# Splitting the gated embedding's weights one stage earlier, with their low halves on GpSimd

## The chip, the cores and the metric

The kernel runs on one core of one Trainium2 chip. The metric is the device time of one execution in microseconds. Before the change it is 3943.43 us, the median of three runs (3941.0 to 3948.16).

## What is computed

One encoder layer over 1280 tokens (1024 + 256) of width 1024: a token mixer, a layer norm that gives `h`, a channel mixer that looks up experts by product keys, a gated embedding, and a second layer norm. The change touches the gated embedding and the two routing steps beside it:

```python
# channel mixer, routing: for each of 8 heads two sets of 128 keys
qh = (xb @ w_pq).reshape(t, 8, 2, 128)
s = jnp.einsum('thpc,hpkc->thpk', qh, peer_keys)
s_top, i_top = lax.top_k(s, 16)
cand = s_top[:, :, 0, :, None] + s_top[:, :, 1, None, :]
best, pos = lax.top_k(cand.reshape(t, 8, 256), 16)
g = jax.nn.softmax(best, axis=-1)
...
# gated embedding, added to the channel mixer's output
ple = jax.nn.sigmoid(h @ w_pg) * (p @ w_pe)      # w_pg 1024x1024, w_pe 256x1024
return layer_norm(ALPHA * h + ffn + ple, ln2_g, ln2_b)
```

Products that need more than half precision are made of two f16 halves: a value (a weight times 64) is rounded to f16 (the high half), what is left is the low half, and three matmuls (high by high, high by low, low by high) are summed (`hi_lo`, line 126).

## The kernel before

The kernel is a row of stages, each a function with its own block of instructions for each engine, semaphores between the engines, and a barrier of all engines at its end. There is no planner: each engine runs its instructions in the order in which they are written, and waits where a `wait_ge` stands.

`best_keys` (line 1205, from about 1027 to 1298 us) takes the 16 half heads one after the other; one of them is called a turn here. For each, SP loads 128 x 1152 f32 of `w_route` (the query weights and the keys) into one of two slots; ScalarE makes the high halves of both (`split_w`, `split_k`), VectorE the low ones; TensorE makes the queries (`project_half`); ScalarE copies them from PSUM and makes their high half (`queries`), GpSimd their low half (line 1356, its only work in this stage); TensorE makes the scores of the half head before (`score`), ScalarE copies them (`scores`), and VectorE finds the 16 best of 128 for each token (`top`: two rounds of maximum and index searches, a copy of the values, line 1329, and of the indices, line 1330). The loops run over pairs of half heads. ScalarE's order in a turn is `queries`, `split_w`, `split_k`, `scores`; VectorE's is `split_w`, `split_k`, `top`.

`best_pairs` (line 1405, to about 1520 us) goes over ten tiles of 128 tokens. Before them it loads the ten 128 x 1024 blocks of `w_ple` (eight of `w_pg`, two of `w_pe`) through a ring of three slots, which lie in buffers that the tiles use later (`names`, and the pair of `hits` and `iota`); ScalarE makes the high halves (line 1489), VectorE the low ones (`w_low`, line 1532). The embedding input `p` goes the same way (lines 1480, 1492, 1615), behind the first loads and the first four high halves. VectorE's ten `w_low` are written between the steps of its first tile (lines 1609 to 1625). TensorE begins with `pe.wait_ge(w_lo_ok, KW)`: no product before the last low half.

In a tile VectorE adds the pairs of best scores (`sums`), finds the best 16 of them (`first_places`, `next_sums`, `next_places`), turns places into columns (`columns`, which also gives the differences for the softmax), and in `picks` compares places with a staircase (`hits`, line 1584), sums the exponentials (line 1586) and multiplies hits by names (line 1589). ScalarE expands the names (line 1502), and then waits for TensorE's gate product, applies the sigmoid (line 1509) and the exponential (line 1511). TensorE makes the gate product `h @ w_pg`, turns the tile before, and makes `p @ w_pe`. VectorE's `gating` multiplies the two; GpSimd adds the result to the accumulator (line 1655).

Of the kernel before, what the change touches and what calls it, by code (L numbers as in the profile page):

```python
# [38 lines left out]
D = 1024  # L39
# [1165 lines left out]
def best_keys(nc, A, R):  # L1205


    with ExitStack() as c:
# [13 lines left out]
        flat_s = ps_s[:].rearrange("p a b -> p (a b)")  # L1222
        w_in = [sem("k_w_in0"), sem("k_w_in1")]
# [5 lines left out]
        @block.sync  # L1229
        def _(sp):  # L1230
            for m in range(2):
                sp.dma_start(w_st[:, m], A["w_route"][m]).then_inc(w_in[m], 16)
            with sp.Fori(1, HP // 2) as i:
                for s in range(2):
                    sp.wait_ge(w_lo_ok, 2 * i + s - 1)
                    sp.wait_ge(k_lo_ok, 2 * i + s - 1)
                    sp.dma_start(w_st[:, s], A["w_route"][2 * i + s]).then_inc(w_in[s], 16)


        @block.scalar  # L1240
        def _(act):
# [110 lines left out]
        @block.gpsimd  # L1352
        def _(pool):
            def queries(m, s):
                pool.wait_ge(q_hi_ok, m + 1)
                pool.tensor_tensor(q_lo[:, s], q[:, s], q_hi[:, s], ALU.subtract).then_inc(q_lo_ok, 1)
            queries(0, 0)
            queries(1, 1)
            with pool.Fori(1, HP // 2) as i:
                queries(2 * i, 0)  # L1360
                queries(2 * i + 1, 1)

# [34 lines left out]

WIDTHS = (16, 8, 8, 8, 4, 4, 4, 4) + (1,) * 8
# [6 lines left out]
def best_pairs(nc, A, R):  # L1405

    with ExitStack() as c:
# [3 lines left out]
        KW = KO + KP  # L1411
        RING = 3
# [14 lines left out]
        w_hi, w_lo = sb("b_w_hi", [P, KW, D], f16), sb("b_w_lo", [P, KW, D], f16)  # L1427
# [3 lines left out]
        in_names = names[:].rearrange("p a n -> p (a n)").bitcast(f32).rearrange("p (s d) -> p s d", d=D)  # L1431
        in_pair = pair[:].rearrange("p s a n -> p (s a n)").bitcast(f32)
        p_st = in_pair[:, 0:KP * NT].rearrange("p (k t) -> p k t", k=KP)
        w_st = [in_names[:, 0], in_names[:, 1], in_pair[:, KP * NT:KP * NT + D]]
# [6 lines left out]
        w_in = [sem(f"b_w_in{r}") for r in range(RING)]  # L1441
        p_in, w_hi_ok, w_lo_ok, p_hi_ok, p_lo_ok, g_mm, e_mm, sig, prod, added = [sem("b_" + n) for n in
            "p_in w_hi_ok w_lo_ok p_hi_ok p_lo_ok g_mm e_mm sig prod added".split()]
# [22 lines left out]
        def is_first(t):  # L1466
            return isinstance(t, int) and t == 0
# [5 lines left out]
        @block.sync  # L1473
        def _(sp):
            for k in range(KW):
                if k >= RING:
                    sp.wait_ge(w_lo_ok, k - RING + 1)
                sp.dma_start(w_st[k % RING], A["w_ple"][k]).then_inc(w_in[k % RING], 16)
                if k == RING - 1:
                    sp.dma_start(p_st, A["p_t"]).then_inc(p_in, 16)  # L1480
                    sp.dma_start(ident[:], A["ident"]).then_inc(consts, 16)
                    sp.dma_start(steps[:].rearrange("p s a -> p (s a)"),
                                 A["stairs"].rearrange("(a n) -> a n", a=1).to_broadcast([P, 2 * TOPK])).then_inc(consts, 16)

        @block.scalar
        def _(act):
            for k in range(KW):
                act.wait_ge(w_in[k % RING], 16 * (k // RING + 1))
                act.activation(w_hi[:, k], w_st[k % RING], ACT.Copy, scale=WSCALE).then_inc(w_hi_ok, 1)
                if k == 3:  # L1490
                    act.wait_ge(p_in, 16)
                    act.activation(p_hi[:], p_st, ACT.Copy).then_inc(p_hi_ok, 1)
            act.wait_ge(jump_ok, 2)
            act.wait_ge(w_lo_ok, KW)
# [27 lines left out]
        def _(dve):  # L1522
# [86 lines left out]
            w_low(0)  # L1609
            w_low(1)  # L1610
            sums(0)
            w_low(2)
            w_low(3)
# [3 lines left out]
            w_low(4)  # L1617
            w_low(5)
            next_sums(0)
            w_low(6)  # L1620
            next_places(0)
            w_low(7)
            columns(0)
            w_low(8)
            w_low(9)
            dve.wait_ge(w_lo_ok, KW)
# [32 lines left out]
        def _(pe):  # L1659
            pe.wait_ge(w_lo_ok, KW)  # L1660
            pe.wait_ge(p_lo_ok, 1)
            pe.wait_ge(consts, consts_all)

            def product(t, out, hi, lo, k0, n_k):
                for k in range(n_k):
                    cols = bass.ds(t * P, P)
                    lhs = hi[:, k, cols], lo[:, k, cols]
                    for half in range(2):
                        n = slice(half * 512, (half + 1) * 512)
                        last = hi_lo(pe, out[:, n], *lhs, w_hi[:, k0 + k, n], w_lo[:, k0 + k, n],  # L1670
                                     k == 0, k == n_k - 1)
# [558 lines left out]
def build(nc, A, outs):  # L2230
    R = Buffers(nc)
    with R.stack:
# [30 lines left out]
        with ExitStack() as tail:  # L2263
# [8 lines left out]
            with ExitStack() as routing:  # L2272
# [3 lines left out]
                with ExitStack() as tops:  # L2276
                    R.top_v = tops.enter_context(nc.sbuf_tensor("top_v", [P, HP, TT, TOPK], f32))
# [47 lines left out]
def _layout(x):  # L2325
# [26 lines left out]
    L["w_ple"] = np.concatenate([a["w_pg"][0].reshape(KO, P, D), a["w_pe"][0].reshape(PLE // P, P, D)], 0)  # L2352
# [22 lines left out]
```

## Time and profile before

| | us |
|---|---|
| median of three runs | 3943.43 |
| the profiled execution: its span | 3940.0 |
| busy, whole span: TensorE / VectorE / ScalarE / GpSimd | 3465.3 / 3008.8 / 1501.9 / 869.9 |
| the key stage | 1027 to 1298 |
| the pair stage | 1299 to 1520 |

The page gives the profiled execution as its span, from the first instruction to the last; no time outside it is shown. The two stages are an eighth of the span; the rest of it is not touched by the change. Engine names in the rows: PE is TensorE, DVE VectorE, ACT ScalarE, POOL GpSimd, SP the engine that issues DMAs here; L1532 is line 1532 of the kernel. PEclk is the clock granted to TensorE as a share of its upper level. Idle time stands in brackets before an instruction, with what ended it.

### The profile page before, as it was taken

What the parts mean: (1) busy time and instruction counts of PE and PEld (TensorE: products, weight loads), DVE (VectorE), ACT (ScalarE), POOL (GpSimd) and SP (SyncE); (2) the same over time, 40 slices, a digit from 0 to 9 for tenths busy, and PEclk for the clock granted to TensorE, in tenths of its full rate; (3) what the DMA queues carried; (4) which work ended last, traced back from release to release, by engine and by line L of the source; (5) the groups of instructions that cost most, each with busy time, mean ns of one, the idle gap of its engine ahead of it and who ended that gap; (6) DMA issues with size and microseconds to landing.
All of it is one profiled execution on the core that took longest, in us unless ns stands there. A gap on an engine that the chain in (4) does not pass through costs nothing.

```text
span 3940.0 us, 59042 instructions
## 1 busy us (share of the span) xinstructions
PE 3465.3 (88%) x19562; PEld 1930.4 (49%) x19562; DVE 3008.8 (76%) x5573; ACT 1501.9 (38%) x2654; POOL 869.9 (22%) x943
## 2 busy tenths in 40 slices
PE   7986679988899486875999999999999999999995
PEld 3545435544465244763454545454545555454543
DVE  3445335545599798995888988888888898888888
ACT  3742334433233343443333333333333333333342
POOL 1210012220011010001233333333332233333333
PEclk9986689999899796557999999999999999999998
DMA  7750268772110103667989989998989898989885
GB/s 263 281 214 14 106 240 273 271 240 100 60 42 24 68 1 100 196 195 283 346 332 356 346 344 346 350 353 342 349 343 363 341 365 334 363 339 361 342 343 192
DMA packets 284839, 996.94 MB, mean 253 GB/s; under 512 B 21008, under 2 KB 124240, under 8 KB 217552
## 3 DMA queue, kind: packets, MB, share of 16 engines
q0 software_dynamic: 110592, 671.14, 45.4%
q1 hardware_dynamic: 174160, 324.66, 22.7%
q8 instruction: 52, 0.85, 0.1%
q14 instruction: 35, 0.29, 0.0%
HBM read 860.45 MB, written 135.27 MB: 253 GB/s over the span
## 4 chain that ended last, share of the span: by engine, by line
PE 22%; DMA 13%; DVE 13%; issue 6%; ACT 1%; DVEq 0%; POOL 0%; POOLq 0%; SPq 0%; ACTq 0%
DMA x_rows<-in_peer_uv,x_index 12%; DVE acc L2055 6%; PE x_ps_a L2196 4%; PE x_ps_a L2191 4%; PE x_ps_a L2192 4%; PE x_ps_v L128 3%; PE x_ps_v L130 3%; PE x_ps_v L129 3%; DVE x_rows L2079 3%; DVE acc L2061 1%; DVE x_w L2092 1%; DVE x_w_lo L2098 1%; DMA x_gate_st<-gate_scratch 1%; ACT x_w L1998 0%; ACT x_w_hi L2004 0%
## 5 line engine op out<-in xcount | busy, mean ns | idle before, releaser
L1950 POOL DMA_INDIRECT x_rows<-in_peer_uv,x_index x512 | 577.5, 1128 | 1082.6 <-DVE acc L2055 947.3
L2055 DVE SCALAR_TENSOR_TENSOR acc<-x_rows,x_share,acc 128x1024 f32<-128x1024 f32 x512 | 655.3, 1280 | 0.0
L128 PE MATMUL x_ps_v<-x_v,x_w_hi 128*128 128x512 f16 x1536 | 588.4, 383 | 74.2 <-DVE acc L2061 74.2
L2191 PE MATMUL x_ps_a<-h_hi,x_u_hi 128*128 128x256 f16 (+1 forms) x2048 | 621.2, 327 | 23.5 <-ACT x_u_hi L1966 16.0
L2192 PE MATMUL x_ps_a<-h_lo,x_u_hi 128*128 128x256 f16 (+1 forms) x2048 | 621.0, 327 | 0.0
L130 PE MATMUL x_ps_v<-x_v,x_w_lo 128*128 128x512 f16 x1536 | 587.7, 383 | 0.0
L129 PE MATMUL x_ps_v<-x_v,x_w_hi 128*128 128x512 f16 x1536 | 587.6, 383 | 0.0
L1986 ACT ACTIVATE x_dots<-x_dots 128x1 f32<-128x1 f32 x512 | 103.6, 202 | 968.6 <-DVE x_dots L2079 968.6
L2079 DVE CUSTOM_DVE_ANT_0 x_rows<-h_lo,x_rows 128x1024 f32<-128x1024 f32 x256 | 312.4, 1220 | 86.4 <-DMA x_rows<-in_peer_uv,x_index 85.9
L2196 PE MATMUL x_ps_a<-h_hi,x_u_lo 128*128 128x256 f16 (+1 forms) x2048 | 375.5, 326 | 0.0
L2079 DVE CUSTOM_DVE_ANT_0 x_rows<-h_hi,x_rows 128x1024 f32<-128x1024 f32 x256 | 312.5, 1221 | 22.6 <-DMA x_rows<-in_peer_uv,x_index 21.7
L128 PEld LDWEIGHTS x_ps_v<-x_v,x_w_hi 128*128 128x128 f16 x1536 | 151.4, 99 | 268.0 <-DVE acc L2061 90.4
L2191 PEld LDWEIGHTS x_ps_a<-h_hi,x_u_hi 128*128 128x128 f16 x2048 | 200.9, 98 | 161.7 <-ACT x_u_hi L1966 16.2
L2192 PEld LDWEIGHTS x_ps_a<-h_lo,x_u_hi 128*128 128x128 f16 x2048 | 200.9, 98 | 136.4 <-issue 0.8
L2196 PEld LDWEIGHTS x_ps_a<-h_hi,x_u_lo 128*128 128x128 f16 x2048 | 200.8, 98 | 132.9
L1803 PE MATMUL g_ps<-g_hot_g,g_hot_j 128*128 128x128 f16 x768 | 195.0, 306 | 61.0 <-DVE g_hot_g L1788 61.0
L2092 DVE TENSOR_TENSOR x_w<-x_w,x_gate 128x512 f32<-128x512 f32 (+1 forms) x256 | 141.8, 554 | 133.0 <-ACT x_w L1998 132.0
L130 PEld LDWEIGHTS x_ps_v<-x_v,x_w_lo 128*128 128x128 f16 x1536 | 151.5, 99 | 185.0 <-issue 6.7
L129 PEld LDWEIGHTS x_ps_v<-x_v,x_w_hi 128*128 128x128 f16 x1536 | 151.5, 99 | 177.3 <-issue 6.2
L2061 DVE SCALAR_TENSOR_TENSOR acc<-x_ps_v,acc 128x1024 f32<-128x1024 f32 x192 | 233.6, 1217 | 0.0
L1948 POOL COPY x_index<-expert 128x4 uint32 (+1 forms) x128 | 64.1, 500 | 638.4 <-DVE acc L2055 361.7
L1975 ACT ACTIVATE x_gate<-x_gate_st 128x1024 f32<-128x1024 f32 x96 | 200.0, 2083 | 10.4 <-DMA x_gate_st<-gate_scratch 7.3
(332 smaller groups left out, 6585.8 us busy)
## 6 DMA issues: line engine op xcount, KB each, us to landing
x_u_st<-in_peer_u_t SPq DMA_DIRECT2D x128, 512.0 KB, 7.1
x_v<-v_scratch SPq DMA_DIRECT2D x128, 512.0 KB, 9.0
gate_scratch<-g_out SPq DMA_DIRECT2D x24, 2048.0 KB, 8.7
x_gate_st<-gate_scratch SPq DMA_DIRECT2D x96, 512.0 KB, 6.7
m_v_st<-in_peer_v POOLq DMA_DIRECT2D x72, 512.0 KB, 5.6
v_scratch<-m_v_out POOLq DMA_DIRECT2D x72, 512.0 KB, 4.4
p_v_st<-in_peer_v POOLq DMA_DIRECT2D x46, 512.0 KB, 8.7
v_scratch<-p_v_out POOLq DMA_DIRECT2D x46, 512.0 KB, 7.0
```

Source lines behind the costliest of these rows:

```text
L128: pe.matmul(out, lhs_hi, rhs_hi, start=first, stop=False)
L129: pe.matmul(out, lhs_hi, rhs_lo, start=False, stop=False)
L130: return pe.matmul(out, lhs_lo, rhs_hi, start=False, stop=last)
L1803: pe.matmul(ps[:, q % 4, u], hot_j[:, s, :, t], hot_g[:, s, 0, :, t], start=True, stop=False)
L1950: pool.indirect_dma_start(rows[:, m % RING], None, uv_all, bass.IndirectOffsetOnAxis(ap=index[:, tile % 2, m % PER_TILE:m % PER_TILE + 1], ...
L1975: act.activation(gate[:, :, t0:t0 + PIECE], gate_st[:].rearrange("p t e -> p e t"), ACT.Copy).then_inc(gate_ok, 1)
L2055: dve.scalar_tensor_tensor(R.acc[:, DT + tile], rows[:, r, D:2 * D], share[:, s:s + 1], R.acc[:, DT + tile], ALU.mult, ALU.add).then_inc(v ...
L2061: dve.scalar_tensor_tensor(R.acc[:, t], ps_v[:, slot], 1 / (VSCALE * GSCALE), R.acc[:, t], ALU.mult, ALU.add).then_inc(added, 1)
L2079: dve.tensor_tensor_reduce(out=rows[:, k % RING, 0:D].rearrange("p (k c) -> p k c", k=KO), in0=h_rows(R, tile), in1=rows[:, k % RING, 0:D] ...
L2191: pe.matmul(out, u_hi[:, e, ko], R.h_hi[:, ko, t], start=ko == 0, stop=False)
L2192: pe.matmul(out, u_hi[:, e, ko], R.h_lo[:, ko, t], start=False, stop=False)
L2196: last = pe.matmul(out, u_lo[:, e, ko], R.h_hi[:, ko, t], start=False, stop=ko == KO - 1)
```

## The change

The split of `w_ple` moves from `best_pairs` into `best_keys`. `w_ple` is laid out as 20 rows of 128 x 512, two in a row for each old block. Two buffers that outlive the key stage, `R.ple_hi` and `R.ple_lo`, take the halves. Staging goes through three slots: the still unused `R.expert` and `R.soft`, and one new buffer.

SP issues the first two rows behind the first two route loads, and then three rows behind the route loads of each of six loop turns (each loop turn is two half heads). ScalarE makes two things of a row: the high half, and the scaled row in place; it has three rows in each loop turn, ahead of the first scores, behind them, and ahead of the second scores. GpSimd subtracts one from the other; VectorE has no part in it. In `best_pairs` all loads, high halves and low halves of the weights go, SP's first load is `p_t`, ScalarE's first work is p's high half, and TensorE starts with the first gate product; its waits for p's low half and for the constants come after that product.

```diff
@@ best_keys, SP
+            for n in range(PLE_EARLY):
+                sp.dma_start(ple_st[n], A["w_ple"][n]).then_inc(ple_in[n], 16)
+            def turn(i, rows, first=False):
                 for s in range(2):
                     sp.wait_ge(w_lo_ok, 2 * i + s - 1)
                     sp.wait_ge(k_lo_ok, 2 * i + s - 1)
                     sp.dma_start(w_st[:, s], A["w_route"][2 * i + s]).then_inc(w_in[s], 16)
+                for r in range(rows):
+                    n, slot, _ = ple_row(i, r)
+                    if not first or r:
+                        sp.wait_ge(ple_lo_ok, n - 2)
+                    sp.dma_start(ple_st[slot], A["w_ple"][n]).then_inc(ple_in[slot], 16)
@@ best_keys, ScalarE
+            def ple_part(n, slot, nth):
+                act.wait_ge(ple_in[slot], 16 * nth)
+                act.activation(R.ple_hi[:, n], ple_st[slot], ACT.Copy, scale=WSCALE).then_inc(ple_hi_ok, 1)
+                act.activation(ple_st[slot], ple_st[slot], ACT.Copy, scale=WSCALE).then_inc(ple_st_ok, 1)
...
             scores(0, 0, True)
+            for n in range(PLE_EARLY):
+                ple_part(n, n, 1)
             with act.Fori(1, HP // 2 - 1) as i:
                 queries(2 * i, 0)
                 split_w(2 * i + 2, 0, 16 * i + 32)
                 split_k(2 * i + 1, 1, 16 * i + 16)
+                ple_part(*ple_row(i, 0))
                 scores(2 * i - 1, 1)
+                ple_part(*ple_row(i, 1))
                 queries(2 * i + 1, 1)
                 split_w(2 * i + 3, 1, 16 * i + 32)
                 split_k(2 * i + 2, 0, 16 * i + 32)
+                ple_part(*ple_row(i, 2))
                 scores(2 * i, 0)
@@ best_keys, GpSimd
+            def ple_part(n, slot, _nth):
+                pool.wait_ge(ple_hi_ok, n + 1)
+                pool.wait_ge(ple_st_ok, n + 1)
+                pool.tensor_tensor(R.ple_lo[:, n], ple_st[slot], R.ple_hi[:, n], ALU.subtract).then_inc(ple_lo_ok, 1)
...
+            with pool.Fori(1, HP // 2 - 1) as i:
                 queries(2 * i, 0)
+                ple_part(*ple_row(i, 0))
+                ple_part(*ple_row(i, 1))
                 queries(2 * i + 1, 1)
+                ple_part(*ple_row(i, 2))
+            queries(HP - 2, 0)
+            queries(HP - 1, 1)
@@ best_pairs, SP and ScalarE
-            for k in range(KW):
-                if k >= RING:
-                    sp.wait_ge(w_lo_ok, k - RING + 1)
-                sp.dma_start(w_st[k % RING], A["w_ple"][k]).then_inc(w_in[k % RING], 16)
...
+            sp.dma_start(p_st, A["p_t"]).then_inc(p_in, 16)
...
-            for k in range(KW):
-                act.wait_ge(w_in[k % RING], 16 * (k // RING + 1))
-                act.activation(w_hi[:, k], w_st[k % RING], ACT.Copy, scale=WSCALE).then_inc(w_hi_ok, 1)
...
+            act.wait_ge(p_in, 16)
+            act.activation(p_hi[:], p_st, ACT.Copy).then_inc(p_hi_ok, 1)
             act.wait_ge(jump_ok, 2)
-            act.wait_ge(w_lo_ok, KW)
@@ best_pairs, VectorE: w_low and its ten calls go
-            def w_low(k):
-                dve.wait_ge(w_hi_ok, k + 1)
-                dve.scalar_tensor_tensor(w_lo[:, k], w_st[k % RING], WSCALE, w_hi[:, k], ALU.mult,
-                                         ALU.subtract).then_inc(w_lo_ok, 1)
...
-            dve.wait_ge(w_lo_ok, KW)
@@ best_pairs, TensorE
-            pe.wait_ge(w_lo_ok, KW)
-            pe.wait_ge(p_lo_ok, 1)
-            pe.wait_ge(consts, consts_all)
...
                 product(t, ps_g[:, s], R.h_hi, R.h_lo, 0, KO).then_inc(g_mm, 1)
-                if not is_first(t):
+                if is_first(t):
+                    pe.wait_ge(p_lo_ok, 1)
+                    pe.wait_ge(consts, consts_all)
+                else:
                     turned(t - 1, 1 - s)
                     pe.wait_ge(prod, t)
```


## Rows read from the trace of the kernel before

**Rows 1.** Busy time by stretch; columns: stretch, length, engines, granted clock, DMA share, GB/s.

```profile
1093.44:1108.10 14.66, 14.66 (x105) 8.73 (x102) 14.21 (x85) 5.12 (x8) 2.62 (x1) 1.00 0.12 40
1298.20:1333.00 34.80, 0.00 (x0) 0.00 (x1) 26.22 (x91) 12.57 (x11) 0.00 (x0) 0.50 0.55 191
1333.00:1350.00 17.00, 17.00 (x72) 7.40 (x73) 5.45 (x6) 7.61 (x6) 0.00 (x0) 0.90 0.00 0
1350.00:1520.00 170.00, 139.72 (x856) 71.97 (x854) 151.51 (x752) 72.96 (x72) 23.52 (x10) 0.95 0.00 1
```

**Rows 2.** Waits, 1299 to 1520: who waited for whom, us in total, times, longest.

```profile
PE b_ps_g L128 <- DVE b_w_lo L1532: 57.7, 1, 57.7
...
DVE b_den L1586 <- ACT b_ex L1511: 11.4, 1, 11.4
...
DVE b_s_g L1578 <- DVE b_best L1544: 2.6, 9, 0.6
```

**Rows 3.** Timeline of VectorE, 1297 to 1350: start, duration, instruction, [idle before it, releaser].

```profile
1297.81 0.24 DVE L1329 COPY top_v<-k_val 128x160 f32<-128x160 f32 x1
...
1299.25 1.68 DVE L1607 TENSOR_TENSOR b_jump<-top_i 128x2400 f16<-128x2400 f16 x1
...
1314.55 2.82 DVE L1615 TENSOR_TENSOR b_p_lo<-b_hits_iota,b_p_hi 128x2560 f16<-128x2560 f32 x1 [1.00 <-ACT b_p_hi L1492]
...
1320.60 1.23 DVE L1532 SCALAR_TENSOR_TENSOR b_w_lo<-b_names,b_w_hi 128x1024 f16<-128x1024 f32 x1
1321.74 1.22 DVE L1532 SCALAR_TENSOR_TENSOR b_w_lo<-b_hits_iota,b_w_hi 128x1024 f16<-128x1024 f32 x1
...
1335.58 2.29 DVE L1584 TENSOR_TENSOR b_hits_iota<-b_place,b_hits_iota 128x4096 f16<-128x4096 f16 x1
1349.28 0.29 DVE L1586 TENSOR_REDUCE b_den<-b_ex 128x8 f32<-128x128 f32 x1 [11.41 <-ACT b_ex L1511]
1349.67 2.29 DVE L1589 TENSOR_TENSOR b_hits_iota<-b_hits_iota,b_names 128x4096 f16<-128x4096 f16 x1
```

**Rows 4.** Timeline of ScalarE, 1312 to 1346.

```profile
1312.20 2.32 ACT L1492 ACTIVATE b_p_hi<-b_hits_iota 128x2560 f16<-128x2560 f32 x1
...
1333.04 3.71 ACT L1502 ACTIVATE b_names<-b_jump 128x2048 f16<-128x2048 f16 x2 [2.12 <-DVE b_w_lo L1532]
1345.24 1.28 ACT L1509 ACT_TABLE_LOAD   x1 [8.49 <-PE b_ps_g L130]
```

**Rows 5.** DMA issues, 1298 to 1335: count, size of one, median us to landing.

```profile
b_names<-in_w_ple SPq DMA_DIRECT2D x7, 512.0 KB, 4.5
...
b_hits_iota<-in_p_t SPq DMA_DIRECT2D x1, 1280.0 KB, 7.9
```

**Rows 6.** Timeline of ScalarE in one turn of the key stage.

```profile
1109.26 1.22 ACT L1269 ACTIVATE k_sc<-k_ps_s 128x1280 f32<-128x1280 f32 x1
1113.37 0.60 ACT L1260 ACTIVATE k_q<-k_ps 128x512 f32<-128x512 f32 x1 [2.90 <-PE k_ps L130]
```

**Rows 7.** Timeline of GpSimd, key stage; last the view of line 1655: min/median/max ns.

```profile
1051.34 2.61 POOL L1356 TENSOR_TENSOR k_q_lo<-k_q,k_q_hi 128x1280 f16<-128x1280 f32 x1 [169.25 <-ACT k_q_hi L1263]
...
1108.28 2.62 POOL L1356 TENSOR_TENSOR k_q_lo<-k_q,k_q_hi 128x1280 f16<-128x1280 f32 x1 [12.03 <-ACT k_q_hi L1263]
...
1269.48 2.61 POOL L1356 TENSOR_TENSOR k_q_lo<-k_q,k_q_hi 128x1280 f16<-128x1280 f32 x1 [12.04 <-ACT k_q_hi L1263]
...
L1655 POOL TENSOR_TENSOR acc<-acc,b_s_g x10: 2344/2352/2360, 1356.1 to 1516.3; 128x1024 f32<-128x1024 f32 x6, 128x1024 f32 x4
```

**Rows 8.** Timeline of VectorE in the key stage: copies and low halves.

```profile
1052.24 2.80 DVE L1301 SCALAR_TENSOR_TENSOR k_w_lo<-k_w_st,k_w_hi 128x1024 f16<-128x1024 f32 x1 [17.20 <-ACT k_w_hi L1246]
...
1110.29 0.71 DVE L1329 COPY top_v<-k_val 128x160 f32 x1
...
1111.07 1.21 DVE L1301 SCALAR_TENSOR_TENSOR k_w_lo<-k_w_st,k_w_hi 128x1024 f16<-128x1024 f32 x1
...
1270.24 1.95 DVE L1329 COPY top_v<-k_val 128x160 f32<-128x160 f32 x1
```

More of the change, by code:

```diff
@@ L1222, in best_keys, with ple_row @@
         flat_s = ps_s[:].rearrange("p a b -> p (a b)")
+        ple_extra = sb("k_ple_st", [P, D // 2], f32)
+        ple_st = [R.expert[:].rearrange("p a b -> p (a b)").bitcast(f32), R.soft[:].rearrange("p a b -> p (a b)"),
+                  ple_extra[:]]
+        ple_in = [sem(f"k_ple_in{r}") for r in range(3)]
+        ple_hi_ok, ple_st_ok, ple_lo_ok = sem("k_ple_hi_ok"), sem("k_ple_st_ok"), sem("k_ple_lo_ok")
+        PLE_EARLY, PLE_EACH = 2, 3
+        PLE_ROUNDS = (PLE_ROWS - PLE_EARLY) // PLE_EACH
+        assert PLE_EARLY + PLE_EACH * PLE_ROUNDS == PLE_ROWS and PLE_ROUNDS == HP // 2 - 2
+        def ple_row(i, r):
+            return PLE_EACH * i + (PLE_EARLY - PLE_EACH + r), (PLE_EARLY + r) % 3, i + (PLE_EARLY - PLE_EACH + r) // 3
         w_in = [sem("k_w_in0"), sem("k_w_in1")]
@@ L1232, in _ @@
                 sp.dma_start(w_st[:, m], A["w_route"][m]).then_inc(w_in[m], 16)
-            with sp.Fori(1, HP // 2) as i:
+            for n in range(PLE_EARLY):
+                sp.dma_start(ple_st[n], A["w_ple"][n]).then_inc(ple_in[n], 16)
+            def turn(i, rows, first=False):
                 for s in range(2):
@@ L1237, in _ @@
                     sp.dma_start(w_st[:, s], A["w_route"][2 * i + s]).then_inc(w_in[s], 16)
+                for r in range(rows):
[3 more added lines that the diff above has]
+                    sp.dma_start(ple_st[slot], A["w_ple"][n]).then_inc(ple_in[slot], 16)
+            turn(1, PLE_EACH, True)
+            with sp.Fori(2, HP // 2 - 1) as i:
+                turn(i, PLE_EACH)
+            turn(HP // 2 - 1, 0)
         @block.scalar
@@ L1356, in queries @@
                 pool.tensor_tensor(q_lo[:, s], q[:, s], q_hi[:, s], ALU.subtract).then_inc(q_lo_ok, 1)
+            def ple_part(n, slot, _nth):
+                pool.wait_ge(ple_hi_ok, n + 1)
+                pool.wait_ge(ple_st_ok, n + 1)
+                pool.tensor_tensor(R.ple_lo[:, n], ple_st[slot], R.ple_hi[:, n], ALU.subtract).then_inc(ple_lo_ok, 1)
             queries(0, 0)
             queries(1, 1)
-            with pool.Fori(1, HP // 2) as i:
+            for n in range(PLE_EARLY):
+                ple_part(n, n, 1)
+            with pool.Fori(1, HP // 2 - 1) as i:
                 queries(2 * i, 0)
+                ple_part(*ple_row(i, 0))
+                ple_part(*ple_row(i, 1))
                 queries(2 * i + 1, 1)
+                ple_part(*ple_row(i, 2))
+            queries(HP - 2, 0)
+            queries(HP - 1, 1)
         @block.tensor
@@ L1395, in _ @@
             score(HP - 1, 1)
+PLE_ROWS = 2 * (D + PLE) // P
 WIDTHS = (16, 8, 8, 8, 4, 4, 4, 4) + (1,) * 8
@@ L1410, in best_pairs @@
         KP = PLE // P
-        KW = KO + KP
-        RING = 3
         ident, unit = sb("b_ident", [P, P], f32), sb("b_unit", [P, 2, P], f16)
@@ L1440, in best_pairs @@
         jump_ok, names_ok, picked = sem("b_jump_ok"), sem("b_names_ok"), sem("b_picked")
-        w_in = [sem(f"b_w_in{r}") for r in range(RING)]
-        p_in, w_hi_ok, w_lo_ok, p_hi_ok, p_lo_ok, g_mm, e_mm, sig, prod, added = [sem("b_" + n) for n in
-            "p_in w_hi_ok w_lo_ok p_hi_ok p_lo_ok g_mm e_mm sig prod added".split()]
+        p_in, p_hi_ok, p_lo_ok, g_mm, e_mm, sig, prod, added = [sem("b_" + n) for n in
+            "p_in p_hi_ok p_lo_ok g_mm e_mm sig prod added".split()]
         LINKS = 11
@@ L1474, in _ @@
         def _(sp):
[L1475 to L1483 removed]
+            sp.dma_start(p_st, A["p_t"]).then_inc(p_in, 16)
+            sp.dma_start(ident[:], A["ident"]).then_inc(consts, 16)
+            sp.dma_start(steps[:].rearrange("p s a -> p (s a)"),
+                         A["stairs"].rearrange("(a n) -> a n", a=1).to_broadcast([P, 2 * TOPK])).then_inc(consts, 16)
         @block.scalar
         def _(act):
[L1487 to L1492 removed]
+            act.wait_ge(p_in, 16)
+            act.activation(p_hi[:], p_st, ACT.Copy).then_inc(p_hi_ok, 1)
             act.wait_ge(jump_ok, 2)
[L1494 removed]
             def tile(t, s):
@@ L1668, in product @@
                     for half in range(2):
-                        n = slice(half * 512, (half + 1) * 512)
-                        last = hi_lo(pe, out[:, n], *lhs, w_hi[:, k0 + k, n], w_lo[:, k0 + k, n],
-                                     k == 0, k == n_k - 1)
+                        n, row = slice(half * 512, (half + 1) * 512), 2 * (k0 + k) + half
+                        last = hi_lo(pe, out[:, n], *lhs, R.ple_hi[:, row], R.ple_lo[:, row], k == 0, k == n_k - 1)
                 return last
@@ L2276, in build @@
                 with ExitStack() as tops:
+                    R.ple_hi = tops.enter_context(nc.sbuf_tensor("ple_hi", [P, PLE_ROWS, D // 2], f16))
+                    R.ple_lo = tops.enter_context(nc.sbuf_tensor("ple_lo", [P, PLE_ROWS, D // 2], f16))
                     R.top_v = tops.enter_context(nc.sbuf_tensor("top_v", [P, HP, TT, TOPK], f32))
@@ L2351, in _layout @@
     L["w_o"] = a["w_o"][0].reshape(KO, P, D)
-    L["w_ple"] = np.concatenate([a["w_pg"][0].reshape(KO, P, D), a["w_pe"][0].reshape(PLE // P, P, D)], 0)
+    w_ple = np.concatenate([a["w_pg"][0].reshape(KO, P, D), a["w_pe"][0].reshape(PLE // P, P, D)], 0)
+    L["w_ple"] = np.ascontiguousarray(w_ple.reshape(-1, P, 2, D // 2).transpose(0, 2, 1, 3).reshape(-1, P, D // 2))
     keys = a["peer_keys"][0].reshape(HP, NKEYS, HALF).transpose(0, 2, 1)
```

13 lines of the change are left out of this document (removed).

## The prediction

> **What bounds the kernel now.** I read the profile from the outside in: first the busy time of the engines by stretch, to see which engine sets the pace of each stage around the change; then the list of waits of the pair stage; then its timeline on VectorE and on ScalarE; then the DMA list; and last the same engines inside the key stage, where the work is put.
>
> The stretches say that the two stages have different bounds [rows 1]. One turn of the key stage (one half head) lasts 14.66 us, and TensorE is busy for 14.66 of them; VectorE has 14.21, ScalarE 5.12, GpSimd 2.62. TensorE sets the pace and VectorE follows 0.45 us behind it. Then from 1298.2 to 1333.0 TensorE does nothing at all while VectorE has 26.22 of 34.8; from 1333 to 1350 it is the other way round, TensorE full and VectorE at 5.45 of 17; and from 1350 to 1520 VectorE has 151.5 of 170, TensorE 139.7.
>
> The waits name the two holes [rows 2]: TensorE stood 57.7 us until the last low half of the embedding's weights was there, and VectorE stood 11.4 us, once, for ScalarE's exponential. After that VectorE's largest sum of waits is 2.6 us over 9 tiles, so the ten pair tiles are one chain of VectorE work, and what ends earlier ahead of it ends the stage earlier.
>
> **The change part by part.** All times are of the profiled execution, whose span is 3940.0; the page shows nothing of it outside the span, and the median of the timed runs, 3943.4, lies 3.4 above. I take the sum off both alike.
>
> (a) Before the pair tiles. VectorE's chain of the first tile, as it runs now [rows 3]: the key stage's last copy at 1297.81, the jumps at 1299.25, p's low half at 1314.55, the first hits at 1335.58, and the product of hits and names at 1349.67. Ten low halves of 128x1024 lie in it; two in a row start 1.14 apart (1320.60, 1321.74), six of them stand between p's low half and the hits. All ten go.
>
> What is then late is p itself. Its high half was made at 1312.20 only because four weights stood ahead of it on ScalarE and three loads ahead of it on the queue [rows 4]. Now its load is the stage's first, issued at about 1299.0. Its 1280 KB landed after 7.9 us with 1536 KB ahead of it; a 512 KB load took 4.5 [rows 5]. Those are my two ends; on the line between them by bytes in the queue (512 to 2816 KB) 1280 KB alone take 5.6. So p lands at 1304.6, its high half (2.32) ends at 1306.9, and p's low half starts at 1307.0, not 1314.55: **7.6 us**. Jumps and sums, done by about 1303, don't hold it.
>
> From p's low half to the hits it is 21.03 now; without six low halves (6 x 1.14 = 6.8) 14.2. The hits start at 1321.2: another **6.8 us**.
>
> (b) VectorE's wait of 11.41 us before the sum of the exponentials [rows 3]. It came about because TensorE began the first gate product only at 1333; ScalarE's first table load for the sigmoid began at 1345.24, after 8.49 us of waiting for that product [rows 4]. In the changed kernel TensorE waits for nothing at the stage's start, so the same product runs from about 1299 to 1311 (12.2 us, slow first matmuls included: TensorE had been idle before both starts). ScalarE makes p's high half until 1306.9, the names (3.71) until 1310.6, the sigmoid with its table load (1.28 and 1.02) until 1313.5. The exponential then waits for VectorE's differences, which come some 9 us after p's low half, at 1316; with its table load it is over by 1317.7, and VectorE asks for it at 1323.5. The whole wait goes: **11.4 us**, with 5.8 to spare. [...]
>
> After that the chain is the old one, from the product of hits and names on: 7.6 + 6.8 + 11.4 = **25.8 us** earlier. With the two ends of p's landing it is 26.9 and 23.5. TensorE doesn't take over: after the second gate product (some 13 us after 1311) it is ready at 1324 or 1325, before the names are picked at 1326.
>
> (c) What the key stage gets. ScalarE: 20 rows of two 128x512 copies. A copy of that size from PSUM took 0.60 [rows 6]; two are about 1.1. In a turn the row ahead of the scores delays their evacuation from 1109.26 to 1110.4, its end to 1111.6, while VectorE takes the scores up at 1112.4, behind its low half of 1111.07 (1.21) and a small one [rows 8]: cover 0.8 us. The row behind the scores falls into ScalarE's 2.90 us of waiting for TensorE before 1113.37. TensorE's next need of these scores' bank is one turn later. Cost nothing; were the cover gone, 20 x 1.1 = 22 us at most.
>
> GpSimd: 20 subtractions of 128x512. No row shows one. In proportion to the 2.62 of 128x1280 it is 1.05; on the line through 2.62 at 1280 and 2.35 at 1024 columns [rows 7] it is 1.8. I take 1.2, half of the 1024 row. GpSimd's own time is free: it is idle for 12 of the 14.66 us [rows 1], and the rows come ahead of the next query's subtraction. What is not free is VectorE: the copy of the top values at 1110.29 took 0.71 and the one at 1270.24 1.95, where 0.24 is its length [rows 3, 8], and both end 0.1 us after GpSimd's subtraction does (1108.28 + 2.62 = 1110.90; 1269.48 + 2.61 = 1272.09) [rows 7]; the weights' low half at 1052.24 took 2.80 and not 1.21, its own length after GpSimd's end at 1051.34 + 2.61. So VectorE's one group of copies and low halves in a turn (1.9 us) waits for GpSimd when they meet, and now GpSimd has up to two more rows behind the query.
>
> [...] If each of the 20 rows stopped VectorE for its length and VectorE set the pace, that would be 24 us by 1.2 each, and nothing would be left of the gain; that is rival A.
>
> Why I cost it at nothing: VectorE doesn't set the pace. It waits 0.47 us in each turn for GpSimd, whose time comes from TensorE. If it is pushed behind one or both rows it runs up to 2.5 us (3.7 at 1.8 a row) later in the turn, stays there, and gains 0.45 back in each turn. Its low half of the weights is read by TensorE a whole turn after it can be made, with some 10 us of cover. And the last rows are done in the turn of 1240; the copy at 1270.24 stood 1.7 us for GpSimd, which swallows what is left of the lag. So the stage ends at 1298.2 as before, or at most 0.9 later.
>
> SP: route loads now stand behind weight loads that wait for GpSimd. A route load that was issued as soon as VectorE's key low half was done waits for the row of the same turn, about 1 us more. Behind the low halves of 1111.07 it is issued at 1112.3 and lands, at 4.5 for a load [rows 5], at 1116.8; ScalarE splits it in the next turn, some 1.3 us ahead of that turn's scores at 1109.26 + 14.66, so at 1122.6: about 6 us of cover. The two early loads come after the first two route loads. Nothing.
>
> **The rivals.**
>
> A. The exclusion is paid in full, and VectorE sets the pace of the key stage. For it: VectorE has no idle time there, and TensorE's lead is 0.45 us. Against it: TensorE's 14.66 of 14.66, the same in every turn. At 1.2 us a row, 24 less 12 x 0.45 of slack: loss 18.6, net 7.2 faster, 3936. At 1.8 a row and no slack: loss 36, net 10 **slower**, 3954. It turns from faster to slower at 25.8 / 20 = 1.3 us a row, and measurably slower (over 7.9) at 1.7.
>
> B. The SP queue closes a loop: a route load waits for a weight load's slot, this for GpSimd, this for ScalarE's copies, these for TensorE's turn, and TensorE for the route load. It decides when a route load lands over 6 us later than I have it; each us beyond costs up to 12 turns x 1 us. At 3 us beyond, 36 lost: 3954. Against it: the slots are freed a turn ahead.
>
> C. The exponential stays late, as ScalarE or TensorE doesn't move as far as I say, and only the first two terms come: 14.4 faster, 3929. Against it: 5.8 us to spare.
>
> **How the numbers follow.** 3943.4 - 25.8 = 3917.6 for the forecast, chance 0.85 with its neighbours from 3911 to 3925 (landing of p 23.5 to 26.9, key stage up to 0.9, clock up to 3.5, and 3 us for the spread of the runs shown). C 0.06, A 0.06 (0.04 of it within the bound, 0.01 on either side), B 0.03 (0.02 slower). I count as measurable what is over 0.2%, 7.9 us. Faster: 0.85 + 0.06 + 0.01 = 0.92; within 0.2%: 0.04 + 0.01 = 0.05; slower: 0.01 + 0.02 = 0.03. Range 3909 to 3928: it takes in most of the forecast and leaves out A, B and the far side of C.
>
> **What would show it.** Right: the key stage's last copy stays at about 1298; TensorE's first gate product starts within 2 us of the stage's start; VectorE's wait for the exponential is gone; the product of hits and names of the first tile starts about 1324; the stretch from there to the stage's end is as long as before. Wrong: a key stage that ends more than 2 us later (VectorE's copies and low halves stretched by more than the lag they can make up: A; TensorE waiting for the weights' low half or a route load: B); p landing after 1307; a rest of the 11.4 us (C); new waits for TensorE or ScalarE in the later tiles.

## The result, and the profile after

The changed kernel takes 3977.53 us (median of four runs, 3971.66 to 3983.73) against 3945.80 us (3941.0 to 3957.1): the ratio is 1.008, with an interval of 1.0055 to 1.0105. It is slower by some 32 us, where 25.8 us faster was forecast. The profiled spans, 3975.8 after and 3940.0 before, say the same.

I read the stages in the order of the prediction, and begin with VectorE's timeline after, 1294 to 1322 (start, duration, instruction, idle before it and what ended it), the answer to [rows 3]:

```profile
1294.89 0.24 DVE L1367 CAST top_i<-k_idx 128x160 f16<-128x160 uint32 x1
...
1305.03 2.83 DVE L1641 TENSOR_TENSOR b_p_lo<-b_hits_iota,b_p_hi 128x2560 f16<-128x2560 f32 x1 [5.12 <-ACT b_p_hi L1528]
...
1319.19 2.29 DVE L1614 TENSOR_TENSOR b_hits_iota<-b_place,b_hits_iota 128x4096 f16<-128x4096 f16 x1
1321.40 0.28 DVE L1616 TENSOR_REDUCE b_den<-b_ex 128x8 f32<-128x128 f32 x1
1321.79 2.29 DVE L1619 TENSOR_TENSOR b_hits_iota<-b_hits_iota,b_names 128x4096 f16<-128x4096 f16 x1
```

The ten low halves of 1.2 us are gone, and so is the 11.41 us of waiting ahead of the sum of the exponentials: that row has no bracket now. From the last cast of the key stage (1297.97 before, 1294.89 here) to the product of hits and names it was 51.70 us and is 26.90: **24.8 us gained**. On ScalarE [rows 4] the order is the forecast one, and p's landing, among the DMA issues of 1295 to 1335 [rows 5], is the one size that is off:

```profile
1302.66 2.34 ACT L1528 ACTIVATE b_p_hi<-b_hits_iota 128x2560 f16<-128x2560 f32 x1 [29.35 <-DMA b_hits_iota<-in_p_t]
1304.91 3.69 ACT L1537 ACTIVATE b_names<-b_jump 128x2048 f16<-128x2048 f16 x2
1308.62 1.28 ACT L1544 ACT_TABLE_LOAD   x1
...
1314.38 0.31 ACT L1546 ACTIVATE b_ex<-b_ex 128x128 f32<-128x128 f32 x1 [2.15 <-DVE b_ex L1594]
```

```profile
b_hits_iota<-in_p_t SPq DMA_DIRECT2D x1, 1280.0 KB, 6.7
```

TensorE begins the first gate product at 1296.01, with the stage; the wait of 57.7 us for the last low half [rows 2] is not there any more. What TensorE stands before it now, 24.0 us, ends with the barrier ahead of the stage.

The key stage pays nothing. From the first high half of the route weights to the last cast it was 266.83 us (1031.14 to 1297.97 in the profile before, which reached that stage 3.2 us later) and is 266.99 (1027.90 to 1294.89). The 3.2 us are not the change's: the profiles of all runs reach this stage somewhere between 1027 and 1033. One turn of it after, busy time by engine as in [rows 1]:

```profile
1093.44:1108.10 14.66, 14.66 (x104) 8.72 (x102) 14.21 (x90) 6.16 (x10) 3.75 (x3) 1.00 0.20 59
```

ScalarE has 1.0 us more and GpSimd 1.1, VectorE and TensorE what they had. GpSimd's new rows took 1.16 to 1.36 us on average, by slot (groups by line and shape, key stage, after; busy us, mean ns, idle before):

```profile
L1398 POOL TENSOR_TENSOR ple_lo<-expert,ple_hi 128x512 f32 x6 | 8.2, 1360 | 4.6 <-ACT expert L1302 4.6
...
L1398 POOL TENSOR_TENSOR ple_lo<-soft,ple_hi 128x512 f32 x6 | 6.9, 1156 | 0.0
```

So the gain of the two stages came. The copies of the dense gates that follow show it handed on, and where it stops (first and last start of tile g_out, before and then after):

```profile
L1817 ACT ACTIVATE g_out<-g_ps x192: 597/599/606, 1529.8 to 1785.0; 128x512 f32<-128x512 f32 x192
```

```profile
L1835 ACT ACTIVATE g_out<-g_ps x192: 597/599/607, 1501.1 to 1756.3; 128x512 f32<-128x512 f32 x192
```

Both are 28.7 us earlier (24.8 of it from the pair stage's start, 3.2 from ahead of the key stage, less its 0.2; the other 0.8 came between the first tile's product and the first copy). But from 1785.0 to the end of the span it was 2155.0 us, and from 1756.3 it is 2219.5: the last stage, the loop over the experts, **lost 64.5 us**, and no line of the diff is in it. These rows of the two pages (instruction queue: packets, MB, share; costliest groups: busy us, mean ns, idle before) show what changed there, before first:

```profile
q14 instruction: 35, 0.29, 0.0%
...
L128 PE MATMUL x_ps_v<-x_v,x_w_hi 128*128 128x512 f16 x1536 | 588.4, 383 | 74.2 <-DVE acc L2061 74.2
...
L2092 DVE TENSOR_TENSOR x_w<-x_w,x_gate 128x512 f32<-128x512 f32 (+1 forms) x256 | 141.8, 554 | 133.0 <-ACT x_w L1998 132.0
...
L1975 ACT ACTIVATE x_gate<-x_gate_st 128x1024 f32<-128x1024 f32 x96 | 200.0, 2083 | 10.4 <-DMA x_gate_st<-gate_scratch 7.3
```

```profile
q14 instruction: 106, 0.87, 0.1%
...
L128 PE MATMUL x_ps_v<-x_v,x_w_hi 128*128 128x512 f16 x1536 | 597.1, 389 | 120.1 <-DVE acc L2079 119.5
...
L2110 DVE TENSOR_TENSOR x_w<-x_w,x_gate 128x512 f32<-128x512 f32 (+1 forms) x256 | 142.2, 556 | 179.7 <-ACT x_w L2016 178.6
...
L1993 ACT ACTIVATE x_gate<-x_gate_st 128x1024 f32<-128x1024 f32 x96 | 198.6, 2069 | 82.4 <-issue 76.3
```

Read from the bottom up: ScalarE stands 76.3 us for "issue", that is for nothing that the profile shows, ahead of its first instruction of a turn; VectorE stands 47 us longer for ScalarE's x_w, TensorE 45 us longer for VectorE's sum. And one instruction queue carries 71 packets more, 8.2 KB each (0.87 MB in 106). ScalarE's timeline at two turns of the loop, after and then before:

```profile
2131.72 2.04 ACT L1993 ACTIVATE x_gate<-x_gate_st 128x1024 f32<-128x1024 f32 x1 [5.96 <-issue]
...
2263.89 2.04 ACT L1993 ACTIVATE x_gate<-x_gate_st 128x1024 f32<-128x1024 f32 x1 [4.44 <-issue]
```

```profile
2149.47 2.09 ACT L1975 ACTIVATE x_gate<-x_gate_st 128x1024 f32<-128x1024 f32 x1 [0.20 <-issue]
...
2277.69 2.10 ACT L1975 ACTIVATE x_gate<-x_gate_st 128x1024 f32<-128x1024 f32 x1 [0.21 <-issue]
```

The stall comes once a turn, where the loop jumps back; 14 jumps in all, so 4.6 us of the 64.5 each. The DMA view of 2020 to 3840 counts the queue's packets inside the loop, after and then before:

```profile
q14 instruction: 66, 0.54, 0.1%
```

```profile
q14 instruction: 1, 0.01, 0.0%
```

So packets of an instruction queue come anew in every turn. In the changed kernel two fall into each of the 14 stalls (2125 to 2132 and 2257 to 2264 have two each) and three into each stretch from one late start to the next stall (2132 to 2257): five a turn. In the kernel before there is none from 2018 to 3828. That the queue is ScalarE's is borne out below, where 128 instructions more on ScalarE add one packet to it: 105 in before_3, 106 in before_131, 107 in before_259, with 52 on the other instruction queue, q8, in all three. No profile shows how many instructions a packet holds; some 128 is my estimate from these three runs. I counted ScalarE's instructions in the compiled program, a count that no profile shows: 1417 instead of 1414. The change takes its splits out of the pair stage and puts waits and copies into the key stage, three more in sum, and the experts' loop, some 267 instructions, begins 3 places further back. The profiles alone, with the experiments below, put the changed kernel's loop between places 1 and 6: 3 more instructions leave it costly, 16 more free it.

### The profile page after: what moved, and what is told of

Its sections match the earlier page's. It is cut to its first block and busy times, and to the rows that moved or that the text cites. A ratio compares the mean times of both kernels' runs of the same rounds, so it can differ in the third digit from the quotient of the medians.

```text
span 3975.8 us, 59193 instructions
## 1 busy us (share of the span) xinstructions
PE 3484.9 (88%) x19562; PEld 1932.5 (49%) x19562; DVE 2997.7 (75%) x5563; ACT 1507.4 (38%) x2684; POOL 925.6 (23%) x963
## 5 line engine op out<-in xcount | busy, mean ns | idle before, releaser
L1968 POOL DMA_INDIRECT x_rows<-in_peer_uv,x_index x512 | 600.1, 1172 | 1139.1 <-DVE acc L2073 1001.6
L128 PE MATMUL x_ps_v<-x_v,x_w_hi 128*128 128x512 f16 x1536 | 597.1, 389 | 120.1 <-DVE acc L2079 119.5
L129 PE MATMUL x_ps_v<-x_v,x_w_hi 128*128 128x512 f16 x1536 | 595.6, 388 | 0.0
L1993 ACT ACTIVATE x_gate<-x_gate_st 128x1024 f32<-128x1024 f32 x96 | 198.6, 2069 | 82.4 <-issue 76.3
L1966 POOL COPY x_index<-expert 128x4 uint32 (+1 forms) x128 | 73.1, 571 | 614.1 <-DVE acc L2073 338.0
```

The source lines that it names most:

```text
L128: pe.matmul(out, lhs_hi, rhs_hi, start=first, stop=False)
L129: pe.matmul(out, lhs_hi, rhs_lo, start=False, stop=False)
L1968: pool.indirect_dma_start(rows[:, m % RING], None, uv_all, bass.IndirectOffsetOnAxis(ap=index[:, tile % 2, m % PER_TILE:m % PER_TILE + 1], ...
L1993: act.activation(gate[:, :, t0:t0 + PIECE], gate_st[:].rearrange("p t e -> p e t"), ACT.Copy).then_inc(gate_ok, 1)
```

## Experiments: the place of ScalarE's loop

The theory: it is the place alone that costs. The rival: something of the changed work itself (its queue traffic, its memory) slows the experts. The edit puts N waits, each satisfied long before, on ScalarE ahead of that loop; nothing is left out:

```diff
             gates(0, 2, None)
+            for _ in range(N):
+                wait_apart(act, u_in[0], 16)
             groups(act, group)
```

First 16 and 3 more, on either kernel:

> The changed kernel with 16 more ScalarE instructions (waits that are already satisfied) ahead of the loop of the last stage, nothing else. Theory 1, code place: the change made ScalarE's program 3 instructions longer ahead of the last stage's loop, and at that place the loop's code is fetched anew at each jump back (66 instruction packets in the loop against 1 before; 76.3 us of ScalarE's waits are put down to issue). 16 instructions further on it stays resident again: about 3977 - 62 = 3915 us, the waits put down to issue at about 3 us, the packets of the instruction queue at about 35. Theory 2, data or time: the last stage is slower as it starts 28 us earlier, or from other SBUF places or DMA phases: 3977 us as the changed kernel, 76 us of issue.

> The kernel before with 3 more ScalarE instructions ahead of the loop of the last stage, so that this loop stands where it stands in the changed kernel; the rest is untouched. Theory 1, code place: 3944 + 65 = about 4009 us, about 76 us of ScalarE's waits in the last stage put down to issue, some 66 instruction packets in the loop. Theory 2, data or time: 3944 us, as before.

> The kernel before with 16 more ScalarE instructions at the same place: a control of the instructions added. Theory 1, code place: past the bad places, 3944 us within 3 us. If added instructions cost by themselves, or any shift is bad: 16 of them as much as 3 or more, 4009 us.

> The changed kernel with 3 more ScalarE instructions at the same place, 6 further on than in the kernel before. [...] If it were the added instructions that heal and not the place, it would lie between 3915 and 3977. Theory 2, data or time: 3977 us.

Then single steps:

> The kernel before with 1 satisfied wait of ScalarE more ahead of the last loop. The loop's jump back stands one instruction on. With code place as the cause the loop turns slow at some step between 0 and 3: either 3945 us with one instruction packet in the loop, or about 4007 us with some 66; nothing in between in the packets. A cause that grows with the number of instructions: about 20 us more.

> The kernel before with 2 satisfied waits of ScalarE more ahead of the last loop. As for one: either 3945 or about 4007 us, and if one is slow, two are. A cause that grows with the number of instructions: about 40 us more.

Measured (place: instructions behind the loop's place in the kernel before; ratio to the kernel before on the same chip; packets of that queue in the whole run; the waits of x_gate for "issue" between 2030 and 3860, a window that holds 13 of the 14 jumps in before_2, before_3, the change and after_3 and all 14 in the other costly runs):

| run | place | us | ratio (interval) | packets | issue, us |
|---|---|---|---|---|---|
| before_1 | 1 | 4009.01 | 1.018 (1.0152–1.0211) | 105 | 79.9 |
| before_2 | 2 | 4005.33 | 1.017 (1.0142–1.0201) | 105 | 72.2 |
| before_3 | 3 | 4007.84 | 1.014 (1.0124–1.0160) | 105 | 72.5 |
| the change | 3 | 3977.53 | 1.008 (1.0055–1.0105) | 106 | 71.0 |
| after_3 | 6 | 3995.30 | 1.011 (1.0091–1.0128) | 106 | 71.0 |
| before_8 | 8 | 4042.94 | 1.026 (1.0230–1.0290) | 105 | 118.1 |
| before_10 | 10 | 3940.93 | 1.000 (0.9988–1.0014) | 35 | 2.8 |
| before_14 | 14 | 3945.89 | 1.001 (0.9999–1.0022) | 35 | 2.9 |
| before_16 | 16 | 3953.34 | 1.001 (0.9992–1.0018) | 35 | 2.8 |
| after_16 | 19 | 3924.01 | 0.993 (0.9908–0.9945) | 36 | 2.9 |
| before_131 | 131 | 4003.07 | 1.016 (1.0118–1.0200) | 106 | 74.1 |
| before_259 | 259 | 4019.39 | 1.020 (1.0171–1.0230) | 107 | 75.8 |

The kernel before, with three idle instructions, loses 59 us (4007.84 against 3948.49), with one already 72 (4009.01 against 3936.94); the changed kernel, with sixteen more, wins 24. The rival falls: the changed work has no part in the loss. Between after_16 and before_16, on two harmless places, the change is worth 29 us.

What about the place decides was asked next. So far the costly places were 1, 2, 3 and 6 and the harmless ones 0, 16 and 19.

> The kernel before with 10 satisfied waits on ScalarE ahead of the experts' loop. [...] Rival (being a multiple of some small number decides, or the stall fades with the distance): between 3945 and 4000.

> The kernel before with 14 satisfied waits. [...] Rival (16 is fast because it is a multiple of a power of two, or because of the distance 16): still slow, about 4005 us and 105 packets.

Forecast were a harmless place for before_14 (3945 us) and a costly one for before_10 (4005 us). before_14 came so, with 3945.89 us, and before_10 did not: it takes 3940.93 us, with 35 packets. The forecast for 10 rested on my estimate, from the counted length of the loop, of how many places in a row are costly, and no run had shown that. So the stretch ends between 6 and 10. Where it ends, and whether it comes back further on, was put to the test; for before_8 about 4005 us and 105 packets were forecast:

> The kernel before with 8 satisfied waits on ScalarE ahead of the experts' loop. [...] Rival (the slow places are 1 to 6 or 7 only, an eight of instructions): 3945 us and 35 packets.

> The kernel before with 131 satisfied waits (3 + 128). If the code comes in blocks of 128 instructions and their borders decide, the loop lies as in before_3: about 4008 us with some 106 packets, waits for issue near 78 us. If the border that counts comes each 256 instructions, or there is one bad place only: about 3950 us and 36 packets (the waits themselves cost under 10 us, once).

> The kernel before with 259 satisfied waits (3 + 256). Borders each 128 or each 256 instructions: as before_3, about 4010 us, some 107 packets. One bad place only: about 3955 us and 37 packets.

All three came out at the costly side, with 105, 106 and 107 packets. The costly stretch reaches from place 1 to 8 (1, 2, 3, 6 and 8 were run), is over before 10, and 128 and 256 instructions on the loop is costly again. This fits a return every 128 instructions. The places alone don't prove the 128: between 20 and 130 none was run, so a return every 32 or 64 would fit them as well, and beyond 128 no harmless place was looked for. What makes a place costly, how much of the loop's code stays at hand from turn to turn and in what pieces, no run shows. How dear the stall is depends on the place: at 8 it is 118.1 us of issue and 4042.94 us in all (2165.93 shows 8.24 us at one jump), and after_3 shows a second stall in each turn, 14.1 us in sum, at x_w. That was not forecast, and why isn't settled; places 4, 5, 7 and 9 were not run.

## Experiments: the steps of the prediction

These start from the changed kernel with 16 waits, the loop at a harmless place, run once more beside them as base_16.

> The changed kernel with 16 satisfied waits of ScalarE ahead of the last stage's loop, once more, as the base of the three kernels beside it: 24 us below the kernel before (0.9926 in the first run). Theory 1, code place: again about 0.993, 3 us of issue waits in the last stage. Theory 2, data or time: a second run of the same program may land at another place in time and be slow again.

3914.23 us, 0.9936 (0.9918 to 0.9955): 28.0 us faster than before. The stage from the last cast to the sum of exponentials is 26.0 us; the key stage 266.95.

**Low halves on VectorE.** The twenty subtractions move from GpSimd to VectorE, scale and subtraction in one, without the second copy on ScalarE (five more waits keep the loop at its place):

```diff
-                pool.tensor_tensor(R.ple_lo[:, n], ple_st[slot], R.ple_hi[:, n], ALU.subtract)
+                dve.scalar_tensor_tensor(R.ple_lo[:, n], ple_st[slot], WSCALE, R.ple_hi[:, n],
+                                         ALU.mult, ALU.subtract)
```

> The base with the low halves of the weights made by VectorE in the key stage (20 times 128x512 from the staged row) in place of GpSimd; ScalarE makes only the high half; 5 more satisfied waits keep the last loop at the same place. If VectorE doesn't set the key stage's pace (the prediction): 20 x 0.65 = 13 us of work, of which 12 x 0.45 are slack and 1.7 are swallowed at the end, so the key stage becomes 6 us longer and the kernel is 18 us below the kernel before. Rival A (VectorE sets the pace): 13 us longer, 11 below. If GpSimd's rows had been costing VectorE their full time: the key stage would not get longer at all.

3936.01 us, 0.9981 (0.9970 to 0.9992), and the key stage is 287.7 us, 20.7 longer, more than any of the three cases had it. VectorE's groups and ScalarE's waits in it:

```profile
L1337 DVE SCALAR_TENSOR_TENSOR k_w_lo<-k_w_st,k_w_hi 128x1024 f16<-128x1024 f32 x16 | 22.7, 1417 | 40.6 <-ACT k_w_hi L1272 39.8 <-issue 0.8
...
L1369 DVE SCALAR_TENSOR_TENSOR ple_lo<-soft,ple_hi 128x512 f32 x6 | 8.9, 1488 | 0.0
...
L1369 DVE SCALAR_TENSOR_TENSOR ple_lo<-k_ple_st,ple_hi 128x512 f32 x6 | 4.1, 681 | 0.0
```

```profile
ACT k_w_hi L1272 <- DMA k_w_st<-in_w_route: 78.2, 14, 9.9
```

A low half takes 0.68 us; in one of the three slots two of six meet GpSimd's query rows and take 3.10 (1163.91, beside GpSimd's 2.96 from 1163.50, and 1229.03, beside its 2.84 from 1228.75), which makes 1.49 on average. The twenty together are 18.5 us. The route loads now stand on the queue behind loads that wait for VectorE, and ScalarE waits 78.2 us for them (6.5 in base_16); 6.2 of that reaches VectorE (40.6 against 34.4), by one wait near the stage's start. VectorE's other held instructions gain 2.6. That is 22.1, near the 20.7. As a sum over VectorE's own time it says where the 20.7 went; who held whom is in TensorE's waits in the stage, base_16 first and then this run:

```profile
PE k_ps L128 <- DVE k_w_lo L1338: 9.6, 1, 9.6
```

```profile
PE k_ps L128 <- DVE k_w_lo L1337: 18.4, 3, 9.1
```

The first wait is the stage's start; now TensorE waits for VectorE's low half twice more, inside the stage. So what is added to VectorE's work, 15.9 us net of the holds, goes into the stage, with the one late load beside it, and slack doesn't hide it.

**GpSimd's rows twice.** Each subtraction is done two times, the second one counting:

```diff
+                pool.tensor_tensor(R.ple_lo[:, n], ple_st[slot], R.ple_hi[:, n], ALU.subtract).then_inc(ple_once, 1)
+                wait_apart(pool, ple_once, n + 1)
                 pool.tensor_tensor(R.ple_lo[:, n], ple_st[slot], R.ple_hi[:, n], ALU.subtract).then_inc(ple_lo_ok, 1)
```

> The base with each of the 20 subtractions of GpSimd done twice. If VectorE's lag behind GpSimd is made up in the turns without rows (the prediction): the key stage grows by no more than 2 us. Rival A (exclusion paid in full, VectorE sets the pace): 20 x 1.16 = 23 us longer, the gain of 24 us gone.

3916.96 us, 0.9944 (0.9924 to 0.9963); the key stage is 268.78 us, 1.8 longer, for 23.8 us more on GpSimd (89.8 against 66.0). The exclusion, that is, an instruction of VectorE that stands while a row of GpSimd runs, is there but not paid by the row: in the changed kernel the weights' low half at 1138.89 took 2.21 us beside GpSimd's row of 1138.86 (1.15), and the one at 1124.38, with no row beside it, 1.22. VectorE's instructions that can be held, by line and shape, in the key stage before (us of busy time ahead of the mean):

```profile
L1301 DVE SCALAR_TENSOR_TENSOR k_w_lo<-k_w_st,k_w_hi 128x1024 f16<-128x1024 f32 x16 | 22.6, 1412 | 33.2 <-ACT k_w_hi L1246 33.2
...
L1329 DVE COPY top_v<-k_val 128x160 f32 x12 | 8.6, 714 | 1.8
...
L1306 DVE SCALAR_TENSOR_TENSOR k_k_lo<-k_w_st,k_k_hi 128x128 f16<-128x128 f32 x16 | 4.5, 278 | 0.0
...
L1329 DVE COPY top_v<-k_val 128x160 f32<-128x160 f32 x4 | 3.6, 894 | 0.1
```

and after:

```profile
L1338 DVE SCALAR_TENSOR_TENSOR k_w_lo<-k_w_st,k_w_hi 128x1024 f16<-128x1024 f32 x16 | 25.6, 1603 | 34.3 <-ACT k_w_hi L1272 33.2 <-issue 1.1
...
L1343 DVE SCALAR_TENSOR_TENSOR k_k_lo<-k_w_st,k_k_hi 128x128 f16<-128x128 f32 x16 | 7.4, 463 | 0.0
...
L1366 DVE COPY top_v<-k_val 128x160 f32 x12 | 3.0, 251 | 1.8
...
L1367 DVE CAST top_i<-k_idx 128x160 f16<-128x160 uint32 x4 | 1.9, 478 | 0.0
L1366 DVE COPY top_v<-k_val 128x160 f32<-128x160 f32 x4 | 1.0, 244 | 0.1
```

The holds have moved: the copies of the top values run free (8.6 + 3.6 before, 3.0 + 1.0 after), the low halves are held instead (27.1 before, 33.0 after). With the casts (3.7 and 4.7) it is 43.0 us before and 41.7 after, so VectorE is not held longer in sum. With rows twice the same groups add up to 43.9, 2.2 more than in base_16, beside the 1.8 of the stage: the longer holds that there are were hardly made up. The 1.8 lies under the 2 us that the prediction's lag would have allowed, so this run alone doesn't tell the two readings apart; fix_dve does. Why the meetings cost no more in sum with 20 rows was not tested.

**p's low half after the places.** VectorE finds the first tile's places and only then waits for p:

```diff
+            first_places(0)
             dve.wait_ge(p_hi_ok, 1)
             dve.tensor_tensor(p_lo[:], p_st, p_hi[:], ALU.subtract).then_inc(p_lo_ok, 1)
-            first_places(0)
```

> The base with VectorE's low half of p put behind the first tile's first places in place of ahead of them, so that VectorE doesn't stand 5.1 us for p's high half. If VectorE's chain bounds the pair stage from its start: 5 us off the stage, about 3919 beside 3924 for the base. If TensorE or ScalarE takes over (p's product, sigmoid and exponential come later): less, or nothing.

3913.27 us, 0.9926 (0.9908 to 0.9944). VectorE's timeline: the wait for p shrinks from 4.6 to 1.72, and the stage to the sum of exponentials from 26.0 to 23.1 us, 2.9 gained of the 5 expected, since the places end before p does. In the whole time it can't be told from base_16.

```profile
1308.54 2.82 DVE L1642 TENSOR_TENSOR b_p_lo<-b_hits_iota,b_p_hi 128x2560 f16<-128x2560 f32 x1 [1.72 <-ACT b_p_hi L1528]
```

**TensorE waits as before.** The waits for p's low half and the constants go back ahead of the first gate product:

```diff
+                if is_first(t):
+                    pe.wait_ge(p_lo_ok, 1)
+                    pe.wait_ge(consts, consts_all)
                 product(t, ps_g[:, s], R.h_hi, R.h_lo, 0, KO).then_inc(g_mm, 1)
-                if is_first(t):
-                    pe.wait_ge(p_lo_ok, 1)
-                    pe.wait_ge(consts, consts_all)
```

> The changed kernel with 16 satisfied waits of ScalarE ahead of the last loop, but TensorE waits for p's low half and the constants before its first gate product, as in the kernel before. It separates the two terms of the pair stage's gain. By the prediction the product then ends at about 1320 in place of 1308, the sigmoid at 1323, and VectorE waits some 4 to 5 us for the exponential again: 4 to 5 us of the 24 lost. If TensorE's early start were worth nothing: the same time as with it.

3923.52 us, 0.9962 (0.9946 to 0.9978). VectorE's wait for the exponential is back, by what the cover doesn't take: counted from the last cast, the product starts 10.7 us later than in base_16 (11.8 for 1.1), and 3.96 of it show. The stage to the sum of exponentials is 29.3 us, 3.3 longer than in base_16. In the whole time the intervals of the two ratios overlap, so the price is read from the stage.

```profile
1325.19 0.28 DVE L1616 TENSOR_REDUCE b_den<-b_ex 128x8 f32<-128x128 f32 x1 [3.96 <-ACT b_ex L1546]
```

## Why the prediction was wrong

The step that failed is "After that the chain is the old one, from the product of hits and names on". In the pair and gate stages it holds; in the experts' loop it does not. The sum stopped at the edges of the two stages and took the rest of the span as given because no line of it changes ("the rest of it is not touched by the change", as it says ahead of the prediction: true of its lines, not of its place in the code). It counted what ScalarE executes and not where ScalarE's code then lies, a term put at nothing: 64.5 us lost there against 24.8 gained. No rival had it, and the three per cent for slower were put on other mechanisms.

Step by step:

- (a) p's low half was to start 9.0 us after the last cast (1307.0 by the clock of before) and starts 10.1 after it. The term that was mis-sized is p's landing: 6.7 us, not 5.6, inside its two ends of 4.5 and 7.9. From p's low half to the hits 14.2 was forecast and 14.16 is measured.
- (b) The wait of 11.4 us is gone whole. The exponential is over at 1314.7, 6.7 us ahead of its use (5.8 forecast), and fix_pewait shows that the earlier gate product makes this cover. The 3.5 us that the range leaves to the clock no run shows: the granted clock read 0.50 from 1296 to 1298, 0.76 to 1300 and 1.00 from there on, and nothing of the wait came back.
- The sum of the two: 25.8 forecast, 24.8 measured, the 1.1 of p's landing between them.
- (c) The key stage costs nothing: 0.2 us, and 0.1 between before_16 and after_16 (265.38 and 265.52). The number came out, but not by the reason given, so that was luck. "VectorE doesn't set the pace" and makes up a lag: fix_dve adds 18.5 us of VectorE work and the stage grows by 20.7 (6.2 of it by a late route load), though TensorE showed 14.66 busy of 14.66 in a turn. The 0.45 us that VectorE was to gain back in each turn is no wait. In the timeline of the turn of [rows 1] it is four pauses of 0.10 to 0.14 us between one instruction and the next, without a releaser, as here:

```profile
1104.91 0.28 DVE L1318 MATCH_REPLACE8 k_rest<-k_val,k_sc 128x128 f32<-128x128 f32 x1
1105.29 2.04 DVE L1322 MAX8 k_val<-k_rest 128x8 f32<-128x128 f32 x10
1107.43 0.09 DVE L1326 MATCH_VALUE_LOAD k_idx<-k_val,k_rest 128x8 f32 x1
```

  What the rows show in its place: VectorE is held by GpSimd no longer in sum than before (41.7 us against 43.0), at other instructions. GpSimd's row, put at 1.2 us, took 1.16 to 1.36 on average, by slot.
- Rival A, the exclusion paid in full: not seen, 1.8 us even with rows twice. Instructions are held (the weights' low halves, 1412 ns on average, became 1603), but a count of rows does not give the price.
- Rival B, the queue's loop: not in the changed kernel; fix_dve, where the slots come free later, shows its first half, 78.2 us of ScalarE's waiting for route loads. Rival C: not seen.

The changed kernel with sixteen idle waits on ScalarE beats both kernels shown (3924.01 and 3914.23 us in two runs, 24 and 28 below before), and with p's low half later as well it took 3913.27.

## What to carry to other kernels

When an edit adds or removes instructions on an engine, every later loop of that engine moves in its code: look at the packets of the instruction queues and at waits for "issue" at a loop's first instruction, and try a few idle instructions ahead of the loop before judging the edit. A run that contradicts a sum should be cut by stage first; here the stages the sum covered came out within 1 us, and the loss lay in one it had left out. An engine that reads as fully busy need not set the pace (TensorE, 14.66 of 14.66 us here, while 18.5 us more on VectorE made the stage 20.7 longer, 6.2 of it by a late load): add work to its neighbour and see whether the stage grows by as much.

## What the hardware showed that was not expected

- One idle instruction ahead of the experts' loop on ScalarE costs 72 us (4009.01 against 3936.94), ten cost nothing (ratio 1.0001); the costly stretch is 8 or 9 places long, as far as the places run show, and 128 and 256 instructions on the loop is costly again.
- At a costly place five packets of 8.2 KB are fetched for each of the 14 jumps (106 in the changed kernel against 36 in after_16) and the first instruction after the jump starts 3 to 9 us late (3.3 in after_3, 9.4 in before_8).
- With the stalls the matmuls of x_ps_v also grow from 383 to 389 ns on average, 24 us over their three groups; the granted clock from 2020 to 3840 reads 0.98 there and 0.99 before. What brings it was not tested.
